# Two slots of a weight stream's ring are handed over at other items

**Trace summary.** One profiled execution on the slowest core, in us unless ns is written; L12 is line 12 of the kernel. 1 busy time (PEld: TensorE's weight loads), 2 busy tenths in 40 slices (PEclk: granted clock), 3 DMA queues, 4 the chain that ended last, 5 costly groups with the idle time before them and its releaser, 6 DMA issues.

```text
span 812.6 us, 8241 instructions; the slowest of 8 cores (800.9 to 812.6 us)
## 1 busy us (share of the span) xinstructions
PE 620.1 (76%) x3569; PEld 312.8 (38%) x3569; DVE 194.7 (24%) x322; ACT 145.0 (18%) x220; POOL 52.7 (6%) x50
## 2 busy tenths in 40 slices
PE   1899999999989775989998666666666666566662
PEld 0666786898835332567732111111111111111110
DVE  3423598945222142246010000000000000000003
ACT  5413342422120242034120000000000000000002
POOL 1100234220121000000000000000000000000000
PEclk9899999999999995999899999999999999999997
DMA  8999999894686999899999999999999999999990
GB/s 250 316 332 339 335 325 315 302 227 142 208 284 196 329 342 334 291 332 344 345 327 342 345 345 348 326 342 347 344 334 338 346 341 339 328 345 344 348 335 24
DMA packets 38333, 251.44 MB, mean 309 GB/s; under 512 B 4653, under 2 KB 4797, under 8 KB 10454
## 3 DMA queue, kind: packets, MB, share of 16 engines
q1 hardware_dynamic: 32634, 230.70, 83.9%
q0 software_dynamic: 5376, 19.95, 7.9%
q10 hardware_dynamic: 288, 0.27, 0.1%
HBM read 249.62 MB, written 1.28 MB: 309 GB/s over the span
## 4 chain that ended last, share of the span: by engine, by line
DMA 57%; PE 36%; DVE 3%; ACT 1%; issue 1%; SPq 1%; POOL 0%; ACTq 0%; DVEq 0%
DMA raw<-weights_dram 55%; PE bank L1168 7%; PE bank L1169 6%; PE bank L1170 6%; PE bank L1138 4%; PE bank L1147 2%; PE bank L1153 2%; DMA late_pages<-vc_dram,idx 2%; DVE lo L780 1%; PE bank L1384 1%; PE bank L1214 1%; ACT whi L533 1%; DVE x_tok L888 1%; PE bank L1181 1%; SPq L415 1%
## 5 line engine op out<-in xcount | busy, mean ns | idle before, releaser
L1147 PE MATMUL bank<-raw,xa 128*34 128x512 f32 x704 | 169.0, 609 | 80.6 <-DMA raw<-weights_dram 80.6
L1153 PE MATMUL bank<-raw,hid_t 128*34 128x512 f32 x352 | 85.5, 609 | 46.5 <-DMA raw<-weights_dram 46.5
L1147 PEld LDWEIGHTS bank<-raw,xa 128*34 128x34 f32 x704 | 37.0, 113 | 203.8 <-DMA raw<-weights_dram 140.7
L1168 PE MATMUL bank<-xh,whi 128*128 128x258 f32 x320 | 96.3, 301 | 11.4 <-DVE lo L780 11.4
L1170 PE MATMUL bank<-xh,lo 128*128 128x258 f32 x320 | 93.6, 292 | 0.0
L1169 PE MATMUL bank<-xl,whi 128*128 128x258 f32 x320 | 93.5, 292 | 0.0
L780 DVE TENSOR_TENSOR lo<-raw,whi 128x2048 fp32r<-128x2048 f32 x28 | 64.1, 2288 | 50.4 <-ACT whi L533 50.4
L533 ACT ACTIVATE whi<-raw 128x2048 fp32r<-128x2048 f32 x28 | 53.5, 1912 | 106.3 <-DMA raw<-weights_dram 91.2
L1168 PEld LDWEIGHTS bank<-xh,whi 128*128 128x128 f32 x320 | 64.1, 200 | 19.5 <-DVE lo L780 13.8
L1101 DVE SCALAR_TENSOR_TENSOR hid<-bank,tk,gate 34x512 f32<-34x512 f32 x11 | 8.3, 752 | 244.3 <-ACT gate L747 244.3
L1169 PEld LDWEIGHTS bank<-xl,whi 128*128 128x128 f32 x320 | 64.2, 200 | 0.1
(11 more groups left out here) (281 smaller groups left out, 521.8 us busy)
## 6 DMA issues: line engine op xcount, KB each, us to landing
raw<-weights_dram SPq DMA_DIRECT2D x212, 1024.0 KB, 32.0
x_raw<-x_fm_dram SPq DMA_DIRECT2D x4, 516.0 KB, 9.9
raw<-x_tm_dram SPq DMA_DIRECT2D x2, 1024.0 KB, 6.3
cc<-cc_dram SPq DMA_DIRECT2D x1, 1161.0 KB, 12.1
mem_more<-mem_fm_dram POOLq DMA_DIRECT2D x1, 1024.0 KB, 12.0
mem_raw<-mem_fm_dram POOLq DMA_DIRECT2D x1, 1024.0 KB, 11.2
s<-s_dram SPq DMA_DIRECT2D x1, 512.0 KB, 13.6
o_sts_dram<-s POOLq DMA_DIRECT2D x1, 512.0 KB, 9.9
```

Source lines behind the costliest of these rows:

```text
L1147: last = mm(out[HALVES[t], :], xa[:, 2 * i + j, :], raw[:, 512 * b:512 * b + 512], start=i == 0 and j == 0, stop=i == 7 and j == 1)
L1153: last = mm(wide(banks, n), stationary, raws[slot_of(w)][:, 512 * n:512 * n + 512], start=first, stop=final)
L1168: mm(out, whi[:, hs, cols], th[:, b, 0:n], start=b == 0, stop=False)
```

**Old kernel.**

- median of 3 runs: 816.78 us
- profiled execution, time: 814.5 us
- its span on the slowest core (all cores): 812.6 us (800.9 to 812.6)
- busy: PE, DVE, ACT: 620.1, 194.7, 145.0 us
- moved by DMA: 251.44 MB, mean 309 GB/s
- chain that ended last: DMA, PE: 57%, 36%
- of it, loads of weights (`raw<-weights_dram`): 55%

**Task.**

```python
h = rmsnorm(xp, g_mix[l])
fq, fk, fv, flogf, gq, gk, gv, gr, glog = mixer_inputs(h, w_in[l], b_forget[l], w_gla_gate[l], b_gla_gate[l])
o_f = fox_prompt(fq, fk, fv, flogf)
S_fin, o_g = gla_prompt(gq, gk, gv, glog)
xp = xp + mixer_output(o_f, o_g, gr, g_gla_head[l], w_out[l], xp.dtype)
mk, mv = memory_kv(mem_prompt, g_mem[l], w_xk[l], w_xv[l])
xp = xp + cross_attn(rmsnorm(xp, g_cross[l]), mk, mv, w_xq[l], w_xo[l])
xp = xp + swiglu(rmsnorm(xp, g_ffn[l]), w_ffn_gate[l], w_ffn_up[l], w_ffn_down[l])
```

**Patch.** The slot with memory `GV0` (number `SLOTS + 1`) enters the ring at out0 instead of gv4, and the slot with memory `S0` (number `SLOTS + 3`) at xq0 instead of out14. Their lists of semaphores stay. Since the items in between then take the oldest slots of the ring, gv4 to gv7 wait for the use of xt0, xt1, gv0 and gv1; out14, out15, mk2 and mk3 wait for the use of out6, out7, mk0 and mk1. From out1 and from xq1 on, each item waits for the same item as before.

```diff
-JOINS = {POS["gv", 4]: (SLOTS + 1, (("yt_ps", 6),)), POS["out", 8]: (SLOTS, (("x_split", 6), ("mem_sq", 2))),
+JOINS = {POS["out", 0]: (SLOTS + 1, (("yt_ps", 6),)), POS["out", 8]: (SLOTS, (("x_split", 6), ("mem_sq", 2))),
          POS["out", 9]: (SLOTS + 2, (("stp_out", 16), ("ogt_ps", 1))), POS["out", 10]: (SLOTS + 4, (("s_dec", GH),)),
-         POS["out", 14]: (SLOTS + 3, (("states_out", 16), ("gla_own", 1))), GU0 + 7: (SLOTS + 5, (("w_used", XO0),)),
+         POS["xq", 0]: (SLOTS + 3, (("states_out", 16), ("gla_own", 1))), GU0 + 7: (SLOTS + 5, (("w_used", XO0),)),
```

**After the run.**

| | before | with the change |
|---|---|---|
| median | 815.8 us (813.87 to 817.33, 5 runs) | 809.73 us (fastest 808.25, 5 runs) |
| profiled execution, time | 814.5 us | 809.62 us |
| spans of the cores | 800.9 to 812.6 us | 799.3 to 807.8 us |

A forecast was written before the change was run, and what follows sets the result against it. The prediction took the kernel as bound by the stream of weights, with the DMA engines full. Gaps of 6 + 4 = 10 us, less one for contention, come off the end: 807.5 us, range 803.5 to 813.5.

The forecast's parts named there:

- 6 + 4 - 1: Gain in us: 6 from the gap at the xt1 wait, 4 from the gap before out14, less one for contention.
- SyncE's wait for the transposes of xt1 lets the stream run dry: Before gv4: SyncE stands 25.7 us, leaving 8.6 us of idle DMA behind it.
- the items gv4 and gv5 fill the gap: At the xt1 wait: two items, about 6 us of transfer, move in; some 2.6 us of the gap stay.
- One microsecond for contention with the value pages: Taken off the 10 us gain because earlier loads may contend with the value pages for DMA.
- a rival 820 us by that way: gv4 delays value pages TensorE waits for; later products come 3 us later, nothing won back; slower by over 0.3%: chance 0.05.
- the dry stretch at SyncE's wait for `gla_own`, ahead of out14, is worth its 4.1 us: Before out14: DMA share 0.59, 4.1 us idle; 9 us of transfer should close it, taking 4 us off the end.
- the stream is bound by its 16 engines, and full up to the end: Weight stream: DMA engines full, share 1.02 at 347 GB/s; staying full, so both gaps come off the end.

**Why the prediction was right in direction and too large.**

The main cause of the outcome is the first slot's move: it lets two loads go out in a stretch in which the DMA engines were idle for 6.1 us before, and that is the whole gain. The prediction was 807.5 us, 9.3 us below the time of before (its terms, 6 + 4 - 1, make 9); measured were 809.73 us, 5.9 us below by the ratio. With the first slot's move alone the kernel took 810.58 us (ratio 0.9926); with the second's alone 815.67 us (ratio 1.0001).

**That SyncE's wait for the transposes of xt1 lets the stream run dry, and that the items gv4 and gv5 fill the gap: right.** Over the eight cores the DMA engines were idle for 6.1 us between 235 and 265 us before, and for none after; without that idle time the kernel is 6 us faster. That the 6 us foretold for this gap came out is partly luck, as two sizes were off and cancelled. The prediction read 8.6 us of idle time from the slowest core and left 2.6 us of it open; the mean over the cores was 6.1 us, and all of it closed. Until that point no two engines lag (of an item's 16 landings, one of each part, the last comes 0.6 us after the 14th), so idle here meant idle for all 16.

**One microsecond for contention with the value pages, and as a rival 820 us by that way: neither seen.** From the start of xt0 to the end of xt1 TensorE took 13.3 us before and 13.1 us after (means over the cores). Core 2 before and core 6 after, the matmuls behind xt0 that wait for pages:

```profile
238.91 1.23 PE L1384 MATMUL bank<-late_pages,prob 128*32 128x512 f32 x8 [2.87 <-DMA late_pages<-vc_dram,idx]
```

```profile
237.10 1.07 PE L1384 MATMUL bank<-late_pages,prob 128*32 128x512 f32 x8 [0.31 <-PE bank L1187]
```

**That the dry stretch at SyncE's wait for `gla_own`, ahead of out14, is worth its 4.1 us: wrong, and this is the step that failed.** The stretch closed as foretold, and the time did not move. A mean DMA share of 0.59 over ten microseconds was read as 16 engines idle for 4.1 us. It was mostly 14 engines that had nothing to do while two were still at work. Stretches of the kernel before (core 2; busy us of each engine, granted clock, DMA share, GB/s):

```profile
327.00:330.00 3.00, 3.00 (x26) 2.95 (x25) 1.52 (x1) 0.47 (x1) 0.00 (x0) 1.00 0.97 399
330.00:333.00 3.00, 3.00 (x28) 3.00 (x27) 2.71 (x7) 0.00 (x0) 0.00 (x0) 1.00 0.18 76
333.00:336.00 3.00, 3.00 (x17) 1.12 (x18) 0.42 (x1) 0.00 (x0) 0.00 (x0) 1.00 0.46 152
```

The 0.18 is about three of 16 engines. Of the 32 landings of the last two loads ahead of the gap, 28 came by 331.5 us and the last four from 334.3 to 337.1 us, 4 us after SyncE had issued out14 at 332.9 us, so the two late engines found next to no gap. An item counts as landed when its last part has; in the gap the others merely waited, and the lag of the two (from the 14th landing of an item to the 16th) fell from 5.9 to 1.4 us. With the second slot moved, the 14 engines run on, the lag stays (6.4, then 6.0 us), items land no earlier on its account, and the 14 run dry later instead, at 375 to 405 us (2.8 us), where the lag falls from 5.7 us (items landing at 375 to 390 us) to 3.1 us (at 395 to 405 us). TensorE shows the same: on the mean of the cores it began the item mk0 5.9 us earlier than before, but mk2, which is loaded after the old gap, only about 3 us; the 14th part of mk2 landed 7.7 us earlier and its last one 3.1 us.

**That the stream is bound by its 16 engines, and full up to the end: only until 295 us.** From there two of them set it, and with the change the other 14 run dry at 375 to 405 us, where loads wait for TensorE's mv panels (with a third of those panels' products left out, the stretch closes). The two get the 34-row loads of x_tok and g_final. The full stream moved 347 GB/s (295 to 305 us of the kernel before), a sixteenth of which is 21.7 GB/s; at that rate half of 272 KB (139,264 bytes) takes an engine an estimated 6.4 us. The lag rises by 5.1 us at x_tok and by 7.1 us at g_final (0.8 to 5.9, and 1.5 to 8.6 us). The Trainium skill, page "DMA: Bandwidth & Descriptors", section "Why a DMA increments its semaphore by 16 and not by 1", says that a load of this kind runs on the largest number of engines, up to 16, that divides the outermost size, that the lowest-numbered ones are taken, and that the semaphore is raised at once for the unused ones. For 34 rows that makes two engines, the same two in both loads. The trace agrees in the count (x_tok's semaphore moves at 275.07, and then just twice, at 303.84 and 306.71 us); which engines they are its records do not show.

**What shows that it is these loads:** split into 32 rows and 2 rows each, with the bytes unchanged, they let the last part of an item land 1.2 us behind the 14th instead of 6.4 us (at 310 to 325 us), the engines are idle for no more than 0.1 us in any of the three stretches that had run dry (235 to 265, 295 to 345 and 375 to 405 us; means over the cores, on one core 1.4 us in the first), and the kernel with the whole change takes 803.93 us (ratio 0.9846 against 0.9928). In that setting the second slot's move is worth nothing either (803.82 us without it). A first theory, that TensorE's late panels gave the second gain back at 375 to 405 us, fell: with those panels shortened the stretch closed and the time was 815.48 us, ratio 0.9986 against 0.9928 of the whole change. Part of why it was slower the traces show: without a dry stretch the two late engines did not catch up, their lag after g_final was 13.8 us against 9.0, and the last 16 items landed 2.9 us later. The rest stays open.

**What to carry to other kernels.**

A mean share of the DMA engines is no measure of what a gap is worth: look first whether all of them are idle, by the spread of an item's landings or by a share that stays near two sixteenths, before a dry stretch is priced. Give every transfer that passes through the queue of a long stream an outermost size that spreads over all engines; 272 KB on two of them put off the last part of every later item by 5 to 7 us. And price a gap that every core has by the mean over the cores, not by the slowest one.

**What the runs showed of the hardware that was not expected.**

- A lag of two engines, once there, goes away only slowly while the queue is full: with the whole change it was 6.4 us at 310 to 325 us and still 5.7 us at 375 to 390 us, some twenty items later (65 us at 3 us each). Behind g_final it fell in 300 us from 9.2 to 8.0 us in the kernel before, and from 9.3 to 6.2 us with the first slot's move alone; its large falls came in dry stretches.
- An engine's packet is faster when the other engines stand: an 8 KB packet took 382 ns on average while all 16 worked (435 to 700 us) and 309 ns while only two did (784 to 790 us of the kernel with the shorter panels). So a dry stretch of 14 engines is time in which the late two catch up.
- TensorE's clock fell after the wait for mk2 with the change, in which TensorE stood idle from 338.6 to 344.3 us (core 6, the granted clock is the third column from the end):

```profile
339.00:342.00 3.00, 0.00 (x0) 0.00 (x0) 0.05 (x1) 1.91 (x1) 0.00 (x0) 1.00 1.00 344
342.00:345.00 3.00, 0.70 (x3) 0.70 (x4) 2.97 (x3) 1.81 (x1) 0.00 (x0) 0.66 1.02 341
345.00:348.00 3.00, 3.00 (x16) 3.00 (x16) 2.94 (x4) 2.70 (x9) 0.00 (x0) 0.50 0.97 347
```

The granted clock of 0.50 is the level of 1.2 GHz. From the start of mk2 to the start of xq0 the cores took 13.6 us on average before and 15.1 us after, so TensorE lost some 1.5 us of its lead here. As two DMA engines set the end, it should not feel this; no run tests that.
